# Expert weights of a mixture-of-experts layer loaded and handed back in halves

### Which function is being tuned?

```python
def expert_block(args):
    e, toks, ws = args
    xb = x_pad[toks]
    hid = jax.nn.silu(xb @ w_gate[e]) * (xb @ w_up[e])
    return (hid @ w_down[e]) * ws[:, None]
out = lax.map(expert_block, (block_expert, buf_tok.reshape(nb, MOE_BLOCK), buf_w.reshape(nb, MOE_BLOCK)))
y = jnp.zeros((T + 1, D), h.dtype).at[buf_tok].add(out.reshape(P, D))
```

### Which lines change?

Each of a block's three 2 MB transfers becomes two of 1 MB, with a semaphore of its own for each half, and the halves are waited for, and handed back, one by one: gate and up in halves of their contraction (k 0 to 3 and 4 to 7), down likewise (k 0 to 1 and 2 to 3). The further blocks' loads use the same semaphores as the loop and wait for the readers of place 0; the expression `used` is 31 for the first further block and 32 + j for the ones after it. The transposes of a further block's input are put ahead of the gate-up of the block before it. The counters kept only for the further blocks are gone.

```diff
@@ -320,20 +320,24 @@
                     ada_load(0, ada_buf[:, :, :], i * 2, "a", i)
                     ada_load(0, arena[:, 0:KD * ADA_W].rearrange("p (k n) -> p k n", k=KD), i * 2 + 1, "b", i)
 
-            def expert_load(l, e_expr, u, before=None, y_before=None, y="y"):
+            def expert_load(l, e_expr, u, before=None, y_before=None):
 
 
                 row = bass.ds(e_expr + l * EXPERTS, 1)
                 parts = [area[:, u * SLOT + lo:u * SLOT + lo + UP].rearrange("p (e g n) -> p e g n", e=1, g=2)
                          for lo in (0, UP, DOWN)]
 
-                if before is not None:
-                    sp.wait_ge(sem(f"gu_{l}"), before)
-                sp.dma_start(parts[0], gate_rows[:, row, :, :]).then_inc(sem(f"wgu_{l}_{u}"), 16)
-                sp.dma_start(parts[1], up_rows[:, row, :, :]).then_inc(sem(f"wgu_{l}_{u}"), 16)
-                if y_before is not None:
-                    sp.wait_ge(sem(f"{y}_{l}"), y_before)
-                sp.dma_start(parts[2], down_rows[:, row, :, :]).then_inc(sem(f"wd_{l}_{u}"), 16)
+
+                for g in range(2):
+                    if before is not None:
+                        sp.wait_ge(sem(f"gu{g}_{l}"), before)
+                    sp.dma_start(parts[0][:, :, g:g + 1, :], gate_rows[:, row, g:g + 1, :]).then_inc(sem(f"wgu{g}_{l}_{u}"), 16)
+                    sp.dma_start(parts[1][:, :, g:g + 1, :], up_rows[:, row, g:g + 1, :]).then_inc(sem(f"wgu{g}_{l}_{u}"), 16)
+
+                for h in range(2):
+                    if y_before is not None:
+                        sp.wait_ge(sem(f"{'dy'[h]}_{l}"), y_before)
+                    sp.dma_start(parts[2][:, :, h:h + 1, :], down_rows[:, row, h:h + 1, :]).then_inc(sem(f"wd{h}_{l}_{u}"), 16)
 
             def moe_loads(l):
 
@@ -365,19 +369,17 @@
                 sp.wait_ge(sem("route_dve"), 4 * l + ROUTED)
                 n_ov = sp.value_load(route[0:1, 0:1], min_val=0, max_val=OVERFLOW)
 
-                sp.wait_ge(sem(f"gu_{l}"), EXPERTS - 1)
-                sp.wait_ge(sem(f"y_{l}"), EXPERTS - 1)
-                sp.sem_inc(sem(f"ov_y_{l}"), GRANT)
                 with sp.If(n_ov > 0), sp.Fori(0, n_ov) as j:
                     e = sp.value_load(route[0:1, bass.ds(j + 1, 1)], min_val=0, max_val=EXPERTS - 1)
-                    sp.wait_ge(sem(f"ov_hid_tr_{l}"), j + GRANT)
-                    expert_load(l, e, 0, None, j + GRANT, "ov_y")
+                    used = j + (j + OVERFLOW) // (OVERFLOW + 1) + EXPERTS - 1
+                    expert_load(l, e, 0, used, used)
 
                 if l == 0:
                     sp.wait_ge(sem("y_0"), EXPERTS)
                     sp.dma_start(area[:, M_QK:AREA].rearrange("p (k n) -> p k n", k=KD), mlstm_rows[:, :, 0:qk]).then_inc(sem("w_qk"), 16)
-                sp.wait_ge(sem(f"y_{l}"), EXPERTS)
-                sp.wait_ge(sem(f"ov_y_{l}"), n_ov + GRANT)
+
+                sp.wait_ge(sem(f"xb_used_{l}"), EXPERTS + 1)
+                sp.wait_ge(sem(f"y_{l}"), n_ov + EXPERTS)
 
                 sp.wait_ge(sem("z_whole"), l + 1)
                 rows = z_dram[l].rearrange("(k t p) d -> p k t d", k=2, p=P)
@@ -779,38 +781,43 @@
                     ins = pe.transpose(ps[:, 2, r * P:(r + 1) * P], rows[:, r, :], ident)
                 ins.then_inc(sem(f"xb_used_{l}"), 1)
 
-            def gate_up(l, u, nth, b, x=None):
+            def gate_up(l, u, nth, b):
 
                 pe.wait_ge(sem(f"xbT_{l}"), b + 1)
 
                 pe.wait_ge(sem(f"hid_{l}"), b)
-                pe.wait_ge(sem(f"wgu_{l}_{u}"), nth * 32 + 32)
                 for k in range(KD):
+                    if k % 4 == 0:
+                        pe.wait_ge(sem(f"wgu{k // 4}_{l}_{u}"), nth * 32 + 32)
                     for h in range(2):
                         ins = pe.matmul(ps[64 * h:64 * h + 64, 0, :].rearrange("p (m n) -> p m n", m=2),
-                                        xbT[u if x is None else x][:, k % 4, k // 4, :],
+                                        xbT[u][:, k % 4, k // 4, :],
                                         w_gu(u)[:, :, k, h * 256:(h + 1) * 256], start=(k == 0), stop=(k == KD - 1))
-                ins.then_inc(sem(f"gu_{l}"), 1)
-
-            def hid_transposes(l, b, done="hid_tr"):
+                    if k % 4 == 3:
+                        ins.then_inc(sem(f"gu{k // 4}_{l}"), 1)
+
+            def hid_transposes(l, b):
                 pe.wait_ge(sem(f"hid_{l}"), b + 1)
                 pe.wait_ge(sem(f"hidT_{l}"), b)
                 units = hid.rearrange("p (q r) -> p r q", r=2)
                 for r in range(2):
                     ins = pe.transpose(ps[:, 6, r * P:(r + 1) * P], units[:, r, :], ident)
-                ins.then_inc(sem(f"{done}_{l}"), 1)
-
-            def down(l, u, nth, b, done="y"):
-
-                pe.wait_ge(sem(f"wd_{l}_{u}"), nth * 16 + 16)
+                ins.then_inc(sem(f"hid_tr_{l}"), 1)
+
+            def down(l, u, nth, b):
+
                 pe.wait_ge(sem(f"hidT_{l}"), b + 1)
 
                 pe.wait_ge(sem(f"zb_{l}"), b + GRANT)
                 for k in range(4):
+                    if k % 2 == 0:
+                        pe.wait_ge(sem(f"wd{k // 2}_{l}_{u}"), nth * 16 + 16)
                     for half in range(2):
                         ins = pe.matmul(ps[64 * half:64 * half + 64, 4, :], hidT[:, k % 2, k // 2, :],
                                         w_dn(u)[:, k, half * 512:(half + 1) * 512], start=(k == 0), stop=(k == 3))
-                ins.then_inc(sem(f"{done}_{l}"), 1)
+                    if k == 1:
+                        ins.then_inc(sem(f"d_{l}"), 1)
+                ins.then_inc(sem(f"y_{l}"), 1)
 
             def moe(l):
                 place(l)
@@ -842,14 +849,15 @@
                 last = EXPERTS - 1
                 step(1, last // 2, last, last // 2, None)
                 down(l, 1, last // 2, last)
+                x_transposes(l, 0, EXPERTS // 2, EXPERTS)
                 pe.wait_ge(sem("route_dve"), 4 * l + ROUTED)
                 n_ov = pe.value_load(route[0:1, 0:1], min_val=0, max_val=OVERFLOW)
-                pe.sem_inc(sem(f"ov_hid_tr_{l}"), GRANT)
                 with pe.If(n_ov > 0), pe.Fori(0, n_ov) as j:
-                    x_transposes(l, 0, j + EXPERTS // 2, j + EXPERTS)
                     gate_up(l, 0, j + EXPERTS // 2, j + EXPERTS)
-                    hid_transposes(l, j + EXPERTS, "ov_hid_tr")
-                    down(l, 0, j + EXPERTS // 2, j + EXPERTS, "ov_y")
+
+                    x_transposes(l, 0, j + EXPERTS // 2 + 1, j + EXPERTS + 1)
+                    hid_transposes(l, j + EXPERTS)
+                    down(l, 0, j + EXPERTS // 2, j + EXPERTS)
 
             def mlstm_project():
 
@@ -1168,11 +1176,11 @@
                        .then_inc(sem(f"xbT_{l}"), 1)
 
                 def sigmoid(b):
-                    act.wait_ge(sem(f"gu_{l}"), b + 1)
+                    act.wait_ge(sem(f"gu1_{l}"), b + 1)
                     act.activation(sig, ps[:, 0, 0:256], ACT.Sigmoid).then_inc(sem(f"sig_{l}"), 1)
 
-                def take_hid(b, done="hid_tr", nth=None):
-                    act.wait_ge(sem(f"{done}_{l}"), b + 1 if nth is None else nth)
+                def take_hid(b):
+                    act.wait_ge(sem(f"hid_tr_{l}"), b + 1)
                     act.activation(hidT, ps[:, 6, 0:256].rearrange("p (r h s) -> p r h s", r=2, h=2), ACT.Copy)\
                        .then_inc(sem(f"hidT_{l}"), 1)
 
@@ -1198,12 +1206,13 @@
                     step(i * 2 + 1, 1)
                     step(i * 2 + 2, 0)
                 step(EXPERTS - 1, 1, last=True)
+                take_x(EXPERTS, 0)
                 act.wait_ge(sem("route_dve"), 4 * l + ROUTED)
                 n_ov = act.value_load(route[0:1, 0:1], min_val=0, max_val=OVERFLOW)
                 with act.If(n_ov > 0), act.Fori(0, n_ov) as j:
-                    take_x(j + EXPERTS, 0)
                     sigmoid(j + EXPERTS)
-                    take_hid(j + EXPERTS, "ov_hid_tr", j + 1 + GRANT)
+                    take_x(j + EXPERTS + 1, 0)
+                    take_hid(j + EXPERTS)
 
             def mlstm_take(job):
                 act.wait_ge(sem("proj1_ready"), job + 1)
@@ -1666,17 +1675,17 @@
                 dve.tensor_copy(route[:, 0:1], CUM[:, EXPERTS - 1:EXPERTS]).then_inc(sem("route_dve"), 1)
 
             def moe(l):
-                def hidden(b, done="hid_tr", nth=None):
+                def hidden(b):
 
                     dve.wait_ge(sem(f"sig_{l}"), b + 1)
-                    dve.wait_ge(sem(f"{done}_{l}"), b if nth is None else nth)
+                    dve.wait_ge(sem(f"hid_tr_{l}"), b)
                     dve.tensor_tensor(hid, sig, ps[:, 0, 0:256], ALU.mult).then_inc(sem(f"silu_{l}"), 1)
                     dve.wait_ge(sem(f"silu_{l}"), b + 1)
                     dve.tensor_tensor(hid, hid, ps[:, 0, 256:512], ALU.mult).then_inc(sem(f"hid_{l}"), 1)
 
-                def take_y(b, u, nth, done="y", y=None):
-
```

(9 more changed lines are left out.)

### Where does the old version spend its time?

How to read it: one execution, slowest core, us unless ns; L and a number is a source line. 1 busy time by engine, 2 the same in 40 slices (tenths; PEclk the granted TensorE clock), 3 DMA queues, 4 the chain that set the end, 5 groups by cost and what they waited for, 6 DMA issues and landing times.

```text
span 2003.4 us, 18453 instructions
## 1 busy us (share of the span) xinstructions
PE 1572.5 (78%) x6631; PEld 714.6 (36%) x6631; DVE 620.0 (31%) x1201; ACT 346.2 (17%) x862; POOL 229.5 (11%) x305
## 2 busy tenths in 40 slices
PE   1797799997777878788763999989587787887782
PEld 0444556654322222222221454454432222222220
DVE  5675579876100000001004344052410000010012
ACT  0213268721101000000001011140110000000000
POOL 1100000001211111111112000100211111111110
PEclk9998669997889988888886899999598988999897
DMA  9642300057699999999968532140489999999986
GB/s 334 225 163 84 116 1 2 1 168 283 239 399 395 414 408 394 411 406 409 416 255 317 198 127 99 50 156 9 177 345 406 406 400 404 413 414 408 403 330 249
DMA packets 124228, 542.67 MB, mean 271 GB/s; under 512 B 20410, under 2 KB 57563, under 8 KB 72724
## 3 DMA queue, kind: packets, MB, share of 16 engines
q1 hardware_dynamic: 113300, 525.22, 66.3%
q0 software_dynamic: 10880, 16.82, 2.3%
HBM read 536.99 MB, written 23.86 MB: 280 GB/s over the span
## 4 chain that ended last, share of the span: by engine, by line
PE 54%; DMA 34%; DVE 6%; SPq 2%; issue 1%; ACT 1%; POOL 1%; PEldq 0%; DVEq 0%; PEld 0%; POOLq 0%; ACTq 0%
DMA area<-in_moe_w_up 31%; PE ps L790 15%; PE ps L811 6%; PE ps L882 6%; PE ps L750 6%; PE ps L623 5%; PE ps L865 3%; PE ps L708 3%; PE ps L721 2%; PE ps L737 2%; DMA ada_bias<-in_ada_b 1%; DVE hn L1375 1%; PE ps L611 1%; DVE ada_acc L1330 1%; PE ps L934 1%
## 5 line engine op out<-in xcount | busy, mean ns | idle before, releaser
L790 PE MATMUL ps<-area,hT 128*64 128x512 f32 x2144 | 552.2, 674 | 229.4 <-DMA area<-in_moe_w_up 229.4
L790 PEld LDWEIGHTS ps<-area,hT 128*64 128x64 f32 x2144 | 166.3, 155 | 569.1 <-issue 333.5
L1673 DVE TENSOR_TENSOR hT<-hT,ps 128x256 f32<-128x256 f32 x67 | 28.2, 421 | 839.8 <-ACT hT L1172 839.8
L811 PE MATMUL ps<-area,hT 128*64 128x512 f32 x1072 | 241.6, 592 | 2.6 <-issue 1.6
L1172 ACT ACTIVATE hT<-ps 128x256 f32<-128x256 f32 x67 | 25.7, 383 | 742.4 <-PE ps L790 742.4
L811 PEld LDWEIGHTS ps<-area,hT 128*64 128x64 f32 x1072 | 77.4, 137 | 152.8 <-issue 152.8
L882 PE MATMUL ps<-area,hT 128*128 128x512 f32 x256 | 113.4, 599 | 0.0
L750 PE MATMUL ps<-area,hT 128*128 128x512 f32 x256 | 110.4, 593 | 1.2 <-ACT hT L1260 0.8
L623 PE MATMUL ps<-area,hT 128*128 128x512 f32 (+1 forms) x256 | 104.9, 567 | 3.2 <-ACT hn L1063 2.2
L513 POOL COPY row_cur<-slot_row 128x1 int32 (+1 forms) x67 | 13.0, 194 | 809.2 <-DVE hn L1682 809.2
L1682 DVE TENSOR_TENSOR hn<-ps,arena 128x512 f32<-128x512 f32 x67 | 46.3, 691 | 155.1 <-PE ps L811 155.1
(11 more groups left out here) (271 smaller groups left out, 1571.4 us busy)
## 6 DMA issues: line engine op xcount, KB each, us to landing
area<-in_moe_w_gate SPq DMA_DIRECT2D x67, 2048.0 KB, 14.4
area<-in_moe_w_up SPq DMA_DIRECT2D x67, 2048.0 KB, 18.9
area<-in_moe_w_down SPq DMA_DIRECT2D x67, 2048.0 KB, 10.7
ada_buf<-in_ada_w SPq DMA_DIRECT2D x21, 1536.0 KB
arena<-in_ada_w SPq DMA_DIRECT2D x11, 1536.0 KB
area<-in_mlstm_w_in SPq DMA_DIRECT2D x3, 4096.0 KB, 14.4
area<-in_nsa_w_in SPq DMA_DIRECT2D x8, 920.0 KB, 14.8
area<-in_nsa_cmp_w SPq DMA_DIRECT2D x2, 2048.0 KB, 11.9
```

Of the source, the lines that this page charges most:

```text
L790: ins = pe.matmul(ps[64 * h:64 * h + 64, 0, :].rearrange("p (m n) -> p m n", m=2), xbT[u if x is None else x][:, k % 4, k // 4, :], w_gu(u ...
L811: ins = pe.matmul(ps[64 * half:64 * half + 64, 4, :], hidT[:, k % 2, k // 2, :], w_dn(u)[:, k, half * 512:(half + 1) * 512], start=(k == 0 ...
```

### How fast was the old version?

| | before |
|---|---|
| time, median of 3 | 2007.36 us (2002.59 to 2011.32) |
| the profiled execution's own time | 2005.52 us |
| its span | 2003.4 us |
| TensorE matmul busy | 1572.5 us (78%) |
| share of the chain of waits: transfers of up weights | 31% |
| share of the chain: gate-up matmuls, down matmuls | 15%, 6% |
| down weights of block 31 issued, layer 0 | 1003.28 us |
| layer 0, last down of a further block begins | 1067.14 us |
| layer 1, gate weights of the further block issued | 1950.58 us |
| layer 1, down of the further block begins | 1975.35 us |

### Did it help?

Faster: a run takes 2.8% less time than it did.

The changed kernel took 1952.31 us (median of 4 runs, 1943.98 to 1954.72) against 2005.36 us for the kernel before (4 runs, 2002.59 to 2011.32). The ratio is 0.9724, 95% interval 0.9692 to 0.9756: 53 us less. The profiled execution took 1951.52 us with a span of 1949.4 us, against a span of 2003.4 us before.

What follows compares the result with a forecast made beforehand. The prediction held the expert loop bound by weight transfers: 8.5 + 11 + 9 us from further blocks and 4 + 2 for starts and loop make 34.5 us, less 2 us for latencies and mLSTM weights, giving 1975 us, range 1963 to 1988.

Steps and rivals of the forecast that it cites:

- The further blocks: Ends of both layers' loops, two blocks in layer 0, one in layer 1: earlier weight loads save 8.5 + 11 + 9 us.
- the loop: Expert loop of both layers: bound by weight transfers, about 16 us a block; gain 0 to 8 us, likeliest 2.
- an earlier hand-back only deepens a queue that is already full: Expert loop: halves move the same bytes in twice the transfers at DMA share 1.00, 408 GB/s; gain likeliest 2 us.
- The layer starts: Start of each layer's expert loop: block 0's first half is handed back mid-way, about 2 us gained per layer.
- The strongest way to the other side: Each gate-up: TensorE's clock falls back twice, gate-up about 13 us, some 1 us for each of 64 blocks, end near 2040 us.

### Why was the prediction wrong?

The prediction was 1975 us with a range of 1963 to 1988; 1952.31 us was measured. The direction was right and the size was not.

**The main cause.** In the loop over experts the transfer queue ran nearly empty in about half of the blocks (under 4 us of transfers left in 25 of 48), and the changed kernel keeps it filled: 10.4 us of transfers are left at the emptiest issue of a block instead of 3.9 us, and a block takes 15.84 instead of 16.25 us. The loop thus had much more to give than was forecast. Of the whole gain, the larger part comes from using the weights in halves, and the smaller part from loading the further blocks' weights earlier. With the halves alone, the further blocks' loads left waiting as before, the kernel took 1964.32 us against 1997.79 us before on its chip, and 38.1 us went from the expert layers. With the earlier loads alone, transfers whole, it took 1979.79 us, and 24.2 us went. Together they take 49.2 us; part of the difference is that both cut the same wait of the first further block.

**The step that failed: "an earlier hand-back only deepens a queue that is already full".** The prediction took the DMA share of 1.00 at 408 GB/s for a full queue, and gave the loop 2 us and the two layer starts 4 us. Blocks 0 to 31 became 12.2 us shorter in layer 0 and 10.3 us in layer 1: 22.5 us where 6 were forecast. Of these, 15.4 us came after block 4, where at most 8 were allowed and 2 were likeliest, and 7.1 us in the first blocks, where 4 were forecast. The rate of 408 GB/s was taken for the limit, but 6.3 MB at that rate are 15.4 us, not about 16, and the kernel before itself reached 420 GB/s in the 9 us ahead of the low shown here. A block of the kernel before, from its timeline (start, length, engine, line; the bracket is idle time and what ended it):

```profile
711.41 0.42 SPq L333 DMA_DIRECT2D area<-in_moe_w_up  x1
716.11 9.70 PE L790 MATMUL ps<-area,hT 128*64 128x512 f32 x32 [5.20 <-DMA area<-in_moe_w_up]
725.64 3.60 PE L811 MATMUL ps<-area,hT 128*64 128x512 f32 x16
729.29 0.37 SPq L336 DMA_DIRECT2D area<-in_moe_w_down  x1
...
731.95 7.09 PE L790 MATMUL ps<-area,hT 128*64 128x512 f32 x32 [1.78 <-DMA area<-in_moe_w_up]
```

SyncE waits for a down's place until 729.29, and all later transfers stand behind that wait. What was issued up to 711.41 has landed by 731.95, so 2.7 us were left in the queue, completion included. The windows ahead of that issue and around it (window, length, busy time of TensorE, its weight loads, VectorE, ScalarE and GpSimd, granted clock, DMA share, GB/s) show the low, 264 GB/s at a DMA share of 0.81:

```profile
719.29:728.29 9.00, 9.00 (x40) 2.85 (x38) 0.84 (x2) 0.38 (x1) 0.00 (x0) 0.88 1.01 420
728.29:732.29 4.00, 2.22 (x14) 1.07 (x12) 0.69 (x1) 0.98 (x2) 1.21 (x3) 1.00 0.81 264
```

The changed kernel, a block at the same place:

```profile
708.34 3.60 PE L816 MATMUL ps<-area,hT 128*64 128x512 f32 x16
710.26 2.05 SPq L340 DMA_DIRECT2D area<-in_moe_w_down  x2
...
715.30 3.65 PE L793 MATMUL ps<-area,hT 128*64 128x512 f32 x16 [2.45 <-DMA area<-in_moe_w_up]
720.74 3.65 PE L793 MATMUL ps<-area,hT 128*64 128x512 f32 x16 [1.78 <-DMA area<-in_moe_w_up]
```

Here 10.5 us are left (710.26 to 720.74), and the rate around the issue does not fall:

```profile
700.26:709.26 9.00, 8.86 (x36) 2.67 (x34) 0.20 (x1) 0.38 (x1) 0.54 (x1) 0.81 1.02 418
709.26:713.26 4.00, 3.59 (x20) 1.45 (x16) 1.33 (x3) 0.75 (x2) 0.18 (x1) 1.00 1.01 420
```

Over blocks 5 to 28 of both layers, the 4 us around the emptiest issue of a block ran at 376 GB/s on the mean before and at 418 GB/s after; 42 GB/s less for 4 us is 0.17 MB, or 0.4 us of transfer, and a block became 0.41 us shorter. TensorE has only the second half, 3.65 us, behind the last landing, so the down is over sooner and SyncE issues sooner. With this early begin alone, places handed back whole, 8.7 us were left on the median and a block took 15.88 us; with the hand-back by halves alone, 5.5 us and 15.94 us.

That the queue and not the halves sets the pace of the loop is shown by a kernel with whole 2 MB transfers in which SyncE issues the next block's gate and up ahead of this block's down: 15.79 us a block and 419 GB/s, against 16.19 us and 409 GB/s in the old order and 15.84 us and 417 GB/s with the change. The other order alone made blocks 0 to 31 of the two layers 22.6 us shorter. The size of the transfer alone did little: 1 MB transfers begun and handed back whole took 16.04 us a block. It had no more left in the queue than with 2 MB (3.7 against 3.8 us), so what these 0.15 us come from stays open.

The Trainium skill, page SBUF — State Buffer, section "The DMA setup-cost knee", advises coalescing into the largest single transfer, as each pays a fixed 2 us or so, mostly for its completion. Here, with several transfers queued, going from 2 MB to 1 MB cost nothing that the traces show (16.19 to 16.04 us a block). The same section of the Trainium skill puts the ceiling on SBUF's side at 436 GB/s; over 400 us and more this case reached 419 GB/s at the most, and the kernel before 408.

**The layer starts** were forecast at 2 us each, from block 0's hand-back. What counted was that block 3's gate-up had 9.96 us of matmuls behind its last landing, and 3.65 us now; the end of that gate-up came 7 us sooner after the first one's start in layer 0. Half of that was gone again by the next block: from the end of block 0's gate-up to that of block 4's the changed kernel took 3.4 us less in layer 0 and 3.7 us less in layer 1. With TensorE waiting for whole weights, and the hand-back still in halves, blocks 0 to 31 took 5.5 and 4.4 us more.

**The further blocks** were forecast at 8.5 + 11 us in layer 0 and 9 us in layer 1, 28.5 us, from loads that are issued earlier, and gave 15.9 + 10.8 = 26.7 us. This part of the mechanism was right, though the near match of the sum hides two effects that it did not have and that work against each other. The first further gate-up of layer 0 ended 10.7 us sooner after block 31's (16.6 instead of 27.3 us), partly since it ran in 7.09 us instead of 8.53 us; the second gained 9.5 us more. Then 4.3 us were lost between its end and the last product (10.4 us instead of 6.1 us). TensorE now first transposes an input for a further block that is never computed, and here it waited 1.96 us for its gather; the last down then ran in 6.58 us, its first 6 us at a granted clock of 0.51, the lower of the two levels (1.2 GHz), where 3.65 us is the higher (2.4 GHz). The prediction saw neither. It is no steady price: in layer 1 of the same run the stretch took 6.3 us, and of the fourteen such stretches of the seven kernels with this transpose twelve took 6.3 to 6.4 us, one 8.3 us and this one 10.4 us.

**The strongest way to the other side** was that TensorE's clock would fall back twice in each block, lengthen the gate-ups to 13 us and the kernel to 2040 us. The opposite happened: the granted clock rose from 0.91 to 0.94 in layer 1's loop, and a gate-up matmul took 652 ns on the mean instead of 674 ns. Of the 67 first halves of a gate-up 28 took over 4 us, where 39 of 67 did before. One such pair of the changed kernel, from its timeline in layer 1:

```profile
1481.97 5.29 PE L793 MATMUL ps<-area,hT 128*64 128x512 f32 x16 [2.40 <-DMA area<-in_moe_w_up]
1487.74 3.65 PE L793 MATMUL ps<-area,hT 128*64 128x512 f32 x16 [0.47 <-DMA area<-in_moe_w_up]
```

TensorE's waits are shorter: over blocks 4 to 31 of both layers the median is 2.3 us before a first half and 1.5 us before a second, at most 3.1 us, where one of 3.0 us on the median and up to 7.6 us stood before a whole gate-up. Of the second halves 63 of 67 took 3.60 to 3.65 us, the higher level, and four some 5.3 us.

**The rest of the difference** is not the change. The expert layers account for 49.2 of the 54.0 us between the profiled spans. The part ahead of them was 6.9 us shorter in the profiled run, and starts of the first expert block spread over 12.8 us in eight profiles of kernels that differ up to there only in how the first weights are transferred; 2.1 us went the other way elsewhere.

### What carries over to other kernels?

A DMA share of 1.00 over some hundred us does not say that the queue is deep enough; a window of 4 us around an issue showed 0.81. At each issue, count how long the transfers that were issued before still run until they land; where that is under 4 us, as here in half of the blocks, work that ends sooner, or an order of issue in which a transfer with a free place does not stand behind one that waits, still raises the rate. Where a stage ends on a landing, halves shorten what is left behind it, and this counts most at starts and ends, where nothing else fills the time.

### What did the runs show of the hardware?

- With a DMA share of 0.99 to 1.01 in every case, the DMA engines moved 404 to 420 GB/s over 300 us and more of the two loops: 16.25 us a block with 3.9 us left in the queue at its emptiest issue, 15.79 us with 12.7 us.
- In the kernel before, 21 of the 25 issues that came with under 4 us of transfers left had under 400 GB/s in the 4 us around them, and none of the 20 with 5 us or more left: in the block shown 264 GB/s over 4 us, against 420 GB/s in the 9 us ahead.
- Eight profiles of kernels with the same computation ahead of the experts reach them between 504.1 and 516.9 us. The router's matmuls took a median of 401 ns in the profile before, at a granted clock of 0.63, and 276 ns in the one after, at 0.96, so the clock is part of it.
- A down of 16 matmuls took 3.65 us or 6.58 us in the same kernel; the first 6 us of the slow one had a granted clock of 0.51, the fast one 1.00.
